# HGRN heads of 10 and 11 slots instead of 12, and eight Strassen pairs instead of six in the in-projection

### What is the reference?

```python
h = _rms_norm(x, g_pre_mix)
z = h @ w_in                      # D_IN = 10 * 1024
q_a, k_a, v_a, g_a, q_b, f_b, i_b, g_b, m_a, m_b = _split_cols(z)
# retention branch: 4 heads of 256, from q_a, k_a, v_a, g_a
...
# HGRN2 branch: 8 heads of 128
f = lbh + (1.0 - lbh) * jax.nn.sigmoid(f_b)
o_b, s_hg_new = _hgrn2(qb, 1.0 - f, vb, jnp.log(f), s_hg, hg_block)
#   S_t = diag(f_t) S_{t-1} + k_t v_t^T,   o_t = S_t^T q_t
o_b = _head_rms(o_b).reshape(B, T, HG_V)
y_b = (jax.nn.silu(g_b) * o_b) @ w_b
mix = jax.nn.sigmoid(m_a) * y_a + jax.nn.sigmoid(m_b) * y_b
x = x + _rms_norm(mix @ w_out, g_post_mix)
u = jnp.square(jax.nn.relu(_rms_norm(x, g_pre_ffn) @ w_up))
x = x + _rms_norm(u @ w_down, g_post_ffn)
```

### What does the change do?

An HGRN head has 10 or 11 slots in turn, and the slots of all eight heads follow one another over 30 blocks, of which the first six slots carry no head. The nine tiles start in slots 0 to 8, without the free slot 3. In a head of 10 slots the transpose of the last tile is done in slot 0 of the next head, after that head's first scores; in a head of 11 slots in its slot 10. NZ, the number of Strassen pairs, goes from 6 to 8. The work of VectorE, ScalarE, GpSimd and the DMA queue moves to the new slots: the first third of the next head's prep_q goes from slots 7 to 9 to slots 6 to 8, the forget gates of its second third from slot 10 to 9, with the first part of its prep_q from slot 11 to 9. On GpSimd the root of the last tile goes into the next head's prep_k, behind its first level, and the root of the first tile from inside prep_k to behind it. The loops over pairs of heads are written out. A weight block begins at slots 0, 3, 6, 9 of one head and at 2, 5, 8 of the next.

```diff
 RET_BLOCKS = 6
 RET_SLOTS = RET_BLOCKS * NC
-HG_BLOCKS = 4
-HG_SLOTS = HG_BLOCKS * NC
+HG_BLOCKS = 30
+HG_START = 6
+HG_LEN = (10, 11, 10, 11, 10, 11, 10, 11)
+HG_AT = [None] * HG_START + [(h, s) for h, n in enumerate(HG_LEN) for s in range(n)]
 RA = 7
-HG_A = (0, 1, 2, 4, 5, 6, 7, 8, 9)
 R_GATE = (7, 8, 13)
-H_GATE = (0, 2, 6)
+H_GATE = (1, 2, 6)
...
-GAP = 2
-NZ = 7 - GAP // 2
+NZ = (72 - 2 - RET_BLOCKS * RH - HG_BLOCKS) // 2
...
-        NRB = 2 + RET_BLOCKS * RH + GAP + HG_BLOCKS * HH
-        NHB = NRB - HG_BLOCKS * HH
+        NHB = 2 + RET_BLOCKS * RH
+        NRB = NHB + HG_BLOCKS
+
+        def hg_slots():
+
+            for q, at in enumerate(HG_AT):
+                yield NHB + q // NC, q % NC, *(at or (None, None))
+
+        def hg_out(h, s):
+
+            if h is None:
+                return None
+            if s == 0:
+                return (h - 1, NT - 1) if h and HG_LEN[h - 1] == NT + 1 else None
+            return (h, s - 2) if 2 <= s < NT + 2 else None
...
-            for h in range(HH):
-                for s in range(HG_SLOTS):
-                    j, c = divmod(s, NC)
-                    n = NHB + HG_BLOCKS * h + j
-                    gemm(n, None, n % 2, c)
-                    if s in HG_A:
-                        hg_a(h, HG_A.index(s))
-                    if s - 2 in HG_A:
-                        out_t(H, h, HG_A.index(s - 2), 1)
-                    if s - 1 in HG_A:
-                        hg_b(h, HG_A.index(s - 1))
+            for n, c, h, s in hg_slots():
+                gemm(n, None, n % 2, c)
...
+                if h is None:
+                    continue
+                if s < NT:
+                    hg_a(h, s)
+                if hg_out(h, s):
+                    out_t(H, *hg_out(h, s), 1)
+                if 1 <= s < NT + 1:
+                    hg_b(h, s - 1)
...
+                    forget(h, 2, h % 2, 48 * h + 16, 9 * h + 3)
+                if s == 6 and h < HH - 1:
+                    forget(h + 1, 0, (h + 1) % 2, 48 * h + 32, 9 * h + 6)
+                if s == 9 and h < HH - 1:
+                    forget(h + 1, 1, h % 2, 48 * h + 48, 9 * h + 9)
...
-                        if s < 2:
-                            prep_q(1, 1 - u, s + 1)
-                        if s == 2:
-                            forget(h, 2)
-                        if 3 <= s <= 5:
-                            prep_q(2, u, s - 3)
-                        if not end:
-                            if s == 6:
-                                forget(h + 1, 0)
-                            if 7 <= s <= 9:
-                                prep_q(0, 1 - u, s - 7)
-                            if s == 10:
-                                forget(h + 1, 1)
-                            if s == 11:
-                                prep_q(1, u, 0)
...
+            for n, c, h, s in hg_slots():
+                end = HG_LEN[-1] - s if h == HH - 1 else None
+                if c == 0:
+                    wlo_block(n + 1, (n + 1) % 2)
...
+                if s < NT:
+                    weights(h, s)
...
+                if hg_out(h, s):
+                    gated(H, *hg_out(h, s), 1)
+                if 1 <= s < NT + 1:
+                    hg_state(h, s - 1)
+                    head_ms(H, h, s - 1, HD)
+                if s < 2:
+                    prep_q(1, (h + 1) % 2, s + 1)
+                if s == 2:
+                    forget(h, 2)
+                if 3 <= s <= 5:
+                    prep_q(2, h % 2, s - 3)
+                if h < HH - 1:
+                    if s == 6:
+                        forget(h + 1, 0)
+                    if 6 <= s <= 8:
+                        prep_q(0, (h + 1) % 2, s - 6)
+                    if s == 9:
+                        forget(h + 1, 1)
+                        prep_q(1, h % 2, 0)
...
-                    prep_k(h, 1, 1 - u, {3: lambda: gated(0), 6: rs(0)})
-                    gated(1)
-                    head_rs(H, h, 1)
-                    head_rs(H, h, 2)
-                    pool.wait_ge(H.att, 9 * h + 4)
-                    prep_k(h, 2, u, {4: rs(3)})
-                    head_rs(H, h, 4)
-                    gated(2)
-                    if final and u == 1:
-                        for t in range(5, NT):
-                            head_rs(H, h, t)
-                    else:
-                        pool.wait_ge(H.att, 9 * h + 7)
-                        prep_k(h + 1, 0, 1 - u, {0: rs(5), 3: rs(6), 6: rs(7)})
-                        pool.wait_ge(H.att, 9 * h + 10)
-                        head_rs(H, h, 8)
-                    ch.reset()
+            def rs(h, t):
+                return lambda: head_rs(H, h, t)
+
+            def hgate(h, c):
+                gate(H, h, c, 1, HZ[3][:, c * CH:(c + 1) * CH].unsqueeze(1))
 
             prep_k(0, 0, 0)
             ch.reset()
-            with pool.Fori(0, HH // 2 - 1) as i:
-                hg_pair(i, False)
-            hg_pair(HH // 2 - 1, True)
+            for h in range(HH):
+                first = {0: rs(h - 1, NT - 1)} if h else {}
+                prep_k(h, 1, (h + 1) % 2, {**first, 5: lambda: hgate(h, 0)})
+                head_rs(H, h, 0)
+                hgate(h, 1)
+                head_rs(H, h, 1)
+                head_rs(H, h, 2)
+                pool.wait_ge(H.att, 9 * h + 4)
+                prep_k(h, 2, h % 2, {4: rs(h, 3)})
+                head_rs(H, h, 4)
+                hgate(h, 2)
+                if h < HH - 1:
+                    pool.wait_ge(H.att, 9 * h + 7)
+                    prep_k(h + 1, 0, (h + 1) % 2, {0: rs(h, 5), 3: rs(h, 6), 6: rs(h, 7)})
+                    pool.wait_ge(H.att, 9 * h + 10)
+                else:
+                    for t in range(5, NT):
+                        head_rs(H, h, t)
```

More of the change, by code:

```diff
@@ L724, in _ @@
                 ret_store(h, 2)
-            for n in range(NHB - GAP, NHB):
-                load_w(n + 2)
-                store_z(n - 1)
             def load_ua(c):
@@ L744, in load_hgate, with stream_store @@
                 sp.dma_start(HZ[3][:, :], zs[35 + 4 * h]).then_inc(H.in_[3], 16)
-            ret_done(sp)
-            load_hgate(0)
-            for h in range(HH):
-                for j in range(HG_BLOCKS):
-                    n = NHB + HG_BLOCKS * h + j
+            def stream_store(h):
+                sp.wait_ge(H.st_ev, 16 * h + 17)
+                sp.dma_start(o["hg_s"][0, :, h].rearrange("b p e -> p b e"), SH8[:, :, :]).then_inc(H.s8_st[0], 16)
+            for n, c, h, s in hg_slots():
+                if c == 0:
@@ L774, in _ @@
-                sp.dma_start(o["hg_s"][0, :, h].rearrange("b p e -> p b e"), SH8[:, :, :]).then_inc(H.s8_st[0], 16)
-                store_u(h, 2)
+                if n == NHB + 1 and c == 2:
+                    ret_done(sp)
+                    load_hgate(0)
+                if h is None:
+                    continue
+                if s == 0 and h:
+                    stream_store(h - 1)
+                    store_u(h - 1, 2)
+                if s == 2:
+                    if h:
+                        sp.wait_ge(H.s8_st[0], 16 * h + 16)
+                    sp.dma_start(SH8[:, :, :], a["state_hgrn"][0, :, h].rearrange("b p e -> p b e"))\
+                        .then_inc(H.s8_in[0], 16)
@@ new lines, in _ @@
+                if s in (3, 6, 9):
+                    sp.wait_ge(H.att, 9 * h + s + 1)
+                    if h < HH - 1:
+                        if s == 3:
+                            z_stored(30 + 4 * h - 2 * NZ)
+                        load_q(h + 1, s // 3 - 1)
+                    else:
+                        load_ua(s // 3 - 1)
+                if s in (5, 8):
+                    store_u(h, s // 3 - 1)
+                if s == 7 and h < HH - 1:
+                    sp.wait_ge(H.gt, 3 * h + 3)
+                    load_hgate(h + 1)
@@ L778, in _ @@
+                if s == 9:
+                    sp.wait_ge(H.st_ev, 16 * h + 9)
+                    sp.dma_start(o["hg_p"][0, 0, h], SH[:, :]).then_inc(H.sr_st, 16)
+            stream_store(HH - 1)
+            store_u(HH - 1, 2)
             store_z(NRB - 1)
@@ L1224, in hg_b @@
                 last.then_inc(H.st_full, 2)
-            for n in range(NHB - GAP, NHB):
-                for c in range(NC):
-                    gemm(n, None, n % 2, c)
[L1230 to L1236, removed]
-                for s in range(HG_SLOTS):
-                    j, c = divmod(s, NC)
-                    n = NHB + HG_BLOCKS * h + j
-                    gemm(n, None, n % 2, c)
-                    if s in HG_A:
-                        hg_a(h, HG_A.index(s))
-                    if s - 2 in HG_A:
-                        out_t(H, h, HG_A.index(s - 2), 1)
-                    if s - 1 in HG_A:
-                        hg_b(h, HG_A.index(s - 1))
+            for n, c, h, s in hg_slots():
+                gemm(n, None, n % 2, c)
+                if (h, s) == (0, 0):
+                    pe.wait_ge(R.kv, 8 * RH + 1)
```

(190 more changed lines are left out.)

### Where does the old version spend its time?

How to read it: one execution, slowest core, us unless ns; L and a number is a source line. 1 busy time by engine, 2 the same in 40 slices (tenths; PEclk the granted TensorE clock), 3 DMA queues, 4 the chain that set the end, 5 groups by cost and what they waited for, 6 DMA issues and landing times. The chain is left out here.

```text
span 2347.6 us, 37061 instructions
## 1 busy us (share of the span) xinstructions
PE 2325.4 (99%) x14240; PEld 2184.5 (93%) x14240; DVE 1378.4 (59%) x2562; ACT 818.0 (35%) x1552; POOL 477.9 (20%) x732
## 2 busy tenths in 40 slices
PE   8999999999999999999999999999999999999998
PEld 7899999999999999999999999988999999888886
DVE  7434355362636777777776434556755556777575
ACT  5223232323222333333232332333555554333233
POOL 1000022221206666566655000000000000000002
PEclk9999999999999999999999999999999999999999
DMA  5212455353724343344334634222434436533424
GB/s 196 85 57 103 145 181 173 123 200 115 234 93 158 116 130 113 114 128 133 108 115 143 203 106 140 100 100 82 150 112 152 137 123 250 191 117 125 170 72 143
DMA packets 256044, 319.23 MB, mean 136 GB/s; under 512 B 10005, under 2 KB 200217, under 8 KB 255769
## 3 DMA queue, kind: packets, MB, share of 16 engines
q1 hardware_dynamic: 255464, 315.67, 40.1%
q0 software_dynamic: 432, 1.57, 0.4%
HBM read 205.53 MB, written 111.67 MB: 135 GB/s over the span
## 5 line engine op out<-in xcount | busy, mean ns | idle before, releaser
L942 PE MATMUL bank<-XH,WHI 128*128 128x384 f32 x1776 | 609.9, 343 | 1.6 <-issue 0.9
L944 PE MATMUL bank<-XH,WLO 128*128 128x384 f32 x1776 | 594.7, 335 | 0.0
L943 PE MATMUL bank<-XL,WHI 128*128 128x384 f32 x1776 | 593.9, 334 | 0.0
L942 PEld LDWEIGHTS bank<-XH,WHI 128*128 128x128 f32 x1776 | 333.8, 188 | 5.6 <-issue 2.4
L943 PEld LDWEIGHTS bank<-XL,WHI 128*128 128x128 f32 x1776 | 333.9, 188 | 0.8
L944 PEld LDWEIGHTS bank<-XH,WLO 128*128 128x128 f32 x1776 | 333.3, 188 | 0.0
L1396 ACT ACTIVATE ZST<-bank 128x384 f32<-128x384 f32 x180 | 88.3, 492 | 377.6 <-PE bank L944 371.8
L1330 PE MATMUL bank<-WSH,USH 128*128 128x512 f32 x448 | 175.3, 391 | 1.0 <-issue 1.0
L1332 PE MATMUL bank<-WSH,USL 128*128 128x512 f32 x448 | 175.3, 391 | 0.0
L1331 PE MATMUL bank<-WSL,USH 128*128 128x512 f32 x448 | 175.1, 391 | 0.0
L1396 ACT ACTIVATE WHI<-WRAW 128x1024 fp32r<-128x1024 f32 (+1 forms) x161 | 135.2, 842 | 114.0 <-PE bank L1057 70.3
(11 more groups left out here) (282 smaller groups left out, 5007.1 us busy)
## 6 DMA issues: line engine op xcount, KB each, us to landing
WRAW<-in_w_in SPq DMA_DIRECT2D x80, 512.0 KB, 4.6
scratch_z<-ZST SPq DMA_DIRECT2D x60, 576.0 KB, 3.2
UOP<-scratch_uq SPq DMA_DIRECT2D x28, 1024.0 KB, 7.4
WRAW<-in_w_up SPq DMA_DIRECT2D x32, 512.0 KB, 5.5
scratch_uq<-U SPq DMA_DIRECT2D x16, 1024.0 KB, 4.0
WQ<-in_w_down SPq DMA_DIRECT2D x16, 1024.0 KB, 5.2
scratch_uq<-SU SPq DMA_DIRECT2D x16, 768.0 KB, 5.5
HZ<-scratch_z SPq DMA_DIRECT2D x63, 192.0 KB, 2.9
```

What stands on the lines that cost most here:

```text
L942: pe.matmul(psum[c][:, 0:CH], WHI[p][:, k, :], XH[:, k, s], start=(k == 0), stop=False)
L943: pe.matmul(psum[c][:, 0:CH], WHI[p][:, k, :], XL[:, k, s], start=False, stop=False)
L944: last = pe.matmul(psum[c][:, 0:CH], WLO[p][:, k, :], XH[:, k, s], start=False, stop=(k == KT - 1))
```

### How long did it take before?

| | before |
|---|---|
| median of 3 runs | 2350.68 us |
| profiled execution | 2349.41 us |
| its span | 2347.6 us |
| TensorE busy | 2325.4 us (99%) |
| VectorE busy | 1378.4 us (59%) |
| ScalarE busy | 818.0 us (35%) |
| GpSimd busy | 477.9 us (20%) |
| busy in the HGRN heads, 761 to 1257 us | TensorE 496.0, VectorE 369.3, ScalarE 156.8, GpSimd 306.6 us |

### What was expected?

The prediction took TensorE to set the time wherever the change acts: 2350.7 - 5.4 (Strassen saving) + 5 (last transposes) + 2.5 (last gates) + 2.5 (first roots) = 2355.3 us; it predicted 2355 us, range 2344 to 2363.

### Did it help?

Change in run time: +0.35%.

The changed kernel takes 2359.24 us (median of 7 runs, 2357.62 to 2360.15) against 2350.68 us before (7 runs, 2349.69 to 2352.55): ratio 1.0035, 95% interval 1.0024 to 1.0047, which is 8.6 us slower. The forecast was 2355 us in a range of 2344 to 2363.

The account below looks back on a forecast made before the run.

Parts of the forecast that it names:

- 5.4 us saved: In-projection: four 128-column blocks of w_in become two more Strassen pairs, 22.1 us a pair against 24.8 plain; saves 5.4 us.
- 10 us of new waits: HGRN heads: 5 us at the last transpose, 2.5 us at the last gates, 2.5 us at the next head's first root.
- TensorE's matmul time bounds the in-projection: Both in-projection stretches: TensorE busy throughout at full clock; span moves only by matmul time removed and waits newly met.
- the last transpose waits about 1.7 us in three 11-slot heads: End of 11-slot heads: TensorE arrives at 945.6, transpose can start near 947.3; three waits of about 1.7 us give 5 us.
- a score tile hides this wait in the 10-slot heads: End of 10-slot heads: a score tile covers the wait for the last tile's root and scale.
- the weight split ahead of the last gates: 10-slot heads: VectorE's weight split falls ahead of the last gates, estimated at 0.6 us each for four heads, 2.5 us.
- the first root of a head comes 0.6 us late four times: Next head's first root, behind the whole key preparation of about 15 us: about 0.6 us late four times, 2.5 us.
- The step that failed: Middle of a head: HGRN tile work stays the same over 84 slots instead of 96; added time lies at a head's end.
- The strongest way to the other side: Dense heads: GpSimd and VectorE run ahead enough that hardly any wait appears, leaving 2345.5 us; faster by over 0.2% given 0.26.

### Why was the prediction right in direction and short in size?

The main cause of the outcome: in the denser heads six short operations of GpSimd and VectorE, whose results TensorE waits for, stand behind longer ones of the same engine that it does not need yet. TensorE waits 15.2 us for them in the HGRN heads, and the two Strassen pairs give back only 5.1 to 5.4 us. Three of these pieces were moved ahead, and nothing else altered: the root (power -0.5 of the head norm) of the last tile and that of tile 5 ahead of GpSimd's key preparation, and the gates of tile 7 ahead of VectorE's weight split. The kernel then took 2345.87 us instead of 2359.24, faster than the 2351.02 us of the kernel before on the same chip. In the trace of the changed kernel the last tile's root could have run at 908.85 us and started at 911.46, behind three operations of the next head of which the first could start only at 909.77. The Trainium skill, "TensorE: Matmul & The Clock Gate", section "Architectural detail: the array is 16× 32×32, not 1× 128×128", calls ScalarE and VectorE strict FIFO and GpSimd strict FIFO per core; the trace agrees.

Point by point, against a forecast of 2355 us, the sum of 5.4 us saved and 10 us of new waits (2355.3 us):

- That TensorE's matmul time bounds the in-projection, so that time there counts in full: right. With six pairs instead of eight and the same heads, the kernel took 2364.30 us, 5.1 us more than with eight; 5.4 us was forecast from the spacing of the matmuls, 0.132 us at 288 columns and 0.172 us at 384. The granted clock is 1.00 in both stretches, which is the 2.4 GHz level, so none of it is a matter of the clock. The stretch from which the price of a plain matmul was read, 1350 to 1400 us, was taken for the in-projection and is the product with w_a behind the heads. The error cost nothing: six slots of the in-projection without head work took 25.0 us, 0.173 us a matmul.
- That the last transpose waits about 1.7 us in three 11-slot heads, since the root stands behind the first level of the next key preparation: right, in size too. It was 1.83 us, 5.5 us in all. With the root alone put ahead of the key preparation the kernel took 2352.45 us, and the same late root put into the kernel before, with its 12-slot heads, cost 12.4 us there, 1.76 to 1.83 us in each of seven heads.
- That a score tile hides this wait in the 10-slot heads: nearly. 0.29 us was left four times, 1.2 us. The scores and their transposes before it cover 1.5 us of 1.8.
- That the weight split ahead of the last gates costs 0.6 us in four heads, estimated: right in kind, 0.83 us measured, 3.3 us instead of 2.5. The split takes 1.23 us, and VectorE had only 0.5 us to spare before the gates in the kernel before.
- That the first root of a head comes 0.6 us late four times, 2.5 us, since it stands behind a whole key preparation: in place, but too much, 0.19 us each, 0.8 us. The root started 2.62 us after its mean square was ready in the four 11-slot heads, 0.19 us too late for TensorE. With the last root put ahead it started 1.57 us after, and TensorE no longer waited for it; a wait of 0.35 us appeared one slot earlier instead.
- The step that failed is the list of the roots in the middle of a head, which the sum did not hold at all. With the free slot 3 gone, the tiles behind it come a slot earlier, while the forget gates that release the next key preparations stay in slots 2 and 6; so each preparation starts a slot later against its tiles. The roots of tiles 5, 7 and 3, which stand inside a preparation, come late, and TensorE waits 0.33 us in seven heads, up to 0.50 us in three and 0.26 us in four, 4.4 us together. Of these the root of tile 5 could be had for nothing: taken ahead of the preparation, slot 7 lost its 0.33 us in all seven heads. For tile 3 the order alone is not enough. Its root started 1.89 us late in all eight heads, and TensorE waited only in the four where VectorE's weight split ran beside it and it took 1.41 us instead of 0.55.

All in all 10 us of waits were forecast and 15.2 us came; 5 us of saving were forecast and came. The difference in the times, 8.6 us, is a little less than the 9.8 us that these two make; by its 95% interval it lies between 5.6 and 11.0 us.

The strongest way to the other side named a time of 2345.5 us, if hardly any wait appeared. 2350.7 less 5.4 is 2345.3. The changed kernel with three pieces moved took 2345.87 us, close to it, but that is in part luck: its condition was not met even there, as TensorE still waited 2.6 us in the heads. A gain of 1.0 us behind the heads, which the traces of all three kernels with eight pairs show (1049.6 us from the last use of the attention weights to the end, against 1050.6 and 1050.7 with six) and which was not forecast, made up for part of it; the rest is not explained.

### What carries over to other kernels?

On an engine that runs in program order, place a short operation that the bounding engine waits for ahead of any long one that is not due, above all where the long one must itself wait for another engine: the short one then fills idle time. When a schedule is made denser, list each short result that the bounding engine takes within a slot or two (here nine roots a head and the gates), and compare for each the time at which it is ready with the arrival of its user; the slack before the change was 0.7 us at the last transpose and 0.5 us at the gates of tile 7, less than what was put ahead of them (three operations of GpSimd, 1.7 us, and a weight split of 1.2 us). And read the loss from the lengths of equal slots, since TensorE's list of waits showed 8.1 us on scales and gates (9.3 us less the 1.2 us of a wait that the kernel before has too) where the slots showed 15.2 us.

### What was not expected of the hardware?

A GpSimd product of 192 elements that takes 0.60 us elsewhere took 1.33 us while VectorE made the weight split from two inputs (898.08 to 899.30 us):

```profile
898.43 1.33 POOL L2668 TENSOR_TENSOR KE<-KK,RR 128x192 f32<-128x192 f32 x1
...
900.48 0.60 POOL L2666 TENSOR_TENSOR KE<-KK,RR 128x192 f32<-128x192 f32 x1
```

The Trainium skill, "GPSIMD Engine Reference", section "1. Specifications", says that GpSimd shares its SBUF interfaces with VectorE and contends with instructions of VectorE that have two SBUF inputs; the trace agrees, with 0.7 us added to one operation. The kernel before has it too: eleven of these products took 1.45 us there, each beside a weight split.

For the root of tile 7, which stands behind this product, the slowdown is not enough to explain a wait: slot 9 was over by 0.50 us in this head, and by 0.07 us in a third head whose product took the same 1.33 us. For the root of tile 3 it decides. Here it is in a 10-slot head, where TensorE did not wait, and in an 11-slot head beside the weight split, where it did (1.89 us late in both):

```profile
948.07 0.55 POOL L2597 TENSOR_TENSOR ORS<-OMS,mhalf 128x1 f32<-128x1 f32 x1
```

```profile
877.56 1.31 DVE L1926 TENSOR_TENSOR WLO<-WRAW,WHI 128x1024 fp32r<-128x1024 f32 x1
877.87 1.41 POOL L2597 TENSOR_TENSOR ORS<-OMS,mhalf 128x1 f32<-128x1 f32 x1
```

The three other 11-slot heads show the same 1.41 us, and the three other 10-slot heads the same 0.55. So the late start alone does not make the 0.26 us of slot 5; it takes the slowdown beside the split as well. No run moved the split away from this root.

A Strassen pair has 0.875 of the columns of two plain blocks and took 22.2 us against 24.8, a ratio of 0.895: a matmul of 288 columns costs 0.457 ns a column (0.1316 us) and one of 384 columns 0.449 ns (0.1724 us), which by itself makes 0.891. So of the arithmetic saving of 12.5% about a sixth does not arrive by the length of a pair, and an eighth by the matmuls alone.
